# First mixer: the state's part taken out of the keys and values on VectorE and GpSimd, and one l2 normalisation for all context chunks

### Which function is being tuned?

```python
q = _l2norm(q) * HEAD_DIM ** -0.5          # x * rsqrt(sum(x^2) + eps), per token and head
k = _l2norm(k)
...
kb = kc * bc                               # keys times beta
a_mat = lower + jnp.eye(CHUNK)             # lower = strict part of (kb k^T) * decay
u = triangular_solve(a_mat, vc * bc)
w = triangular_solve(a_mat, kb * jnp.exp(gc)[..., None])
...
v_new = ui - einsum('bhck,bhkv->bhcv', wi, s)
o = einsum('bhck,bhkv->bhcv', qi * jnp.exp(gi)[..., None], s) + einsum('bhij,bhjv->bhiv', attn, v_new)
s = s * jnp.exp(g_last)[..., None] + einsum('bhck,bhcv->bhkv', ki * jnp.exp(g_last - gi)[..., None], v_new)
```

### What does the change do?

- `wT`, `nwT` and the product of `nwT` with the state go. For the samples, keys times state (`KS`) are multiplied during level 2; VectorE scales them by beta and decay during level 3 (`seen`), GpSimd subtracts them from the scaled values (`rest`), and one product with the inverse gives the new values. The context, whose state is zero, uses the scaled values as they are.
- The broadcast of the cumulated gates and that of beta reach PSUM by transposes of already cumulated values, where matmuls with a triangle or the identity were.
- For the context, all three mixers drop the products of the queries with the zero state, what is computed for them alone (decayed queries, decay factors), and the decay of the state; the clearing of the states goes too.
- For the context, the eight query and key chunks are squared as they come; two matmuls with ones, two Ln, two Exp and two products then normalise all of them behind chunk 11. The samples keep the norm of each chunk.
- Two of the gathers and dot products of context rows move from turn 2 to the next stages; four gathers now stand ahead of the subtraction in GpSimd's order.

The diff, cut to its core (the same edits for the zero state in the other two mixers are left out):

```diff
-              "rn": view(W0 + 3088, 2, TS), "vT": view(W0 + 4112, H, TS)}
+              "rn": view(W0 + 3088, 2, TS), "vT": view(W0 + 4112, H, TS), "sqP": view(W0 + 2064, 2 * H, P), "rnP": view(W0 + 3088, 2 * H, P)}
...
-            u |= {"kbe": u["rep"], "khat": u["brep"], "qg": u["eGR"], "DT": u["GRm"], "vn": u["X"], "nwT": u["Y"],
+            u |= {"seen": u["rep"], "khat": u["brep"], "qg": u["eGR"], "DT": u["GRm"], "vn": u["X"],
...
-        TURN_DOTS = (0, 0, 8, 12)
+        TURN_DOTS = (0, 0, 6, 12)
...
-        DOTS_AT = {"rtp": 44, "rt": 3, "rto": 12, "hgp": 4}
+        DOTS_AT = {"rtp": 44, "rt": 3, "rto": 14, "hgp": 4}
...
                         w(dnp.act, ("raw", i - 2))
-                    if 3 <= i < 3 + 2 * H:
+                    if s == "P":
+                        if i == 10:
+                            w(dnp.act, ("sq", 2 * H - 1))
+                            for half in (0, 1):
+                                dnp.pe.mark(mm(ps[6 + half][:, :], C["ones"], DN["sqP"][:, 4 * half:4 * half + 4, :].rearrange("p c t -> p (c t)"),
+                                               start=True, stop=True), ("nrm", half))
+                    elif 3 <= i < 3 + 2 * H:
...
                         for h in range(H):
-                            last = mm(U["ps"][0][:, h * P:(h + 1) * P], U["rep"][:, h, :], C[f"valid{d}"], start=True, stop=True)
+                            last = nc.tensor.transpose(U["ps"][0][:, h * P:(h + 1) * P], U["rep"][:, h, :], C["ident"])
                         dn.pe.mark(last, ("GR", d, n))
...
-                            last = mm(U["ps"][1][:, h * P:(h + 1) * P], U["brep"][:, h, :], C["ident"], start=True, stop=True)
+                            last = nc.tensor.transpose(U["ps"][1][:, h * P:(h + 1) * P], U["brep"][:, h, :], C["ident"])
...
                             dn_row(n, lv // 2)
+                        if lv == 2 and s == "S":
+                            for d in DIRS:
+                                U = DNU[d]
+                                w(dn.dve, ("khat", d, n))
+                                for h in range(H):
+                                    last = mm(U["ps"][3][:, h * P:(h + 1) * P], U["kst"][:, h, :], heads(states[:, 0, d, :])[:, h, :], start=True, stop=True)
+                                dn.pe.mark(last, ("KS", d, n))
                     for d in DIRS:
                         U = DNU[d]
-                        B = U["ps"]
                         w(dn.dve, ("XT", LEVELS - 1, d, n))
-                        w(dn.dve, ("kbe", d, n))
+                        w(dn.pool, ("vb" if s == "P" else "rest", d, n))
                         for h in range(H):
-                            last = mm(B[0][:, h * P:(h + 1) * P], U["kbe"][:, h, :], U["XT"][:, h, :], start=True, stop=True)
-                        dn.pe.mark(last, ("wT", d, n))
-                    for d in DIRS:
-                        U = DNU[d]
-                        B = U["ps"]
-                        w(dn.act, ("nwT", d, n))
-                        w(dn.pool, ("vb", d, n))
-                        for h in range(H):
-                            mm(B[1][:, h * P:(h + 1) * P], U["XT"][:, h, :], U["vb"][:, h, :], start=True, stop=False)
-                            last = mm(B[1][:, h * P:(h + 1) * P], U["nwT"][:, h, :], heads(states[:, 0, d, :])[:, h, :], start=False, stop=True)
+                            last = mm(U["ps"][1][:, h * P:(h + 1) * P], U["XT"][:, h, :], U["vb"][:, h, :], start=True, stop=True)
                         dn.pe.mark(last, ("vnew", d, n))
...
                         w(dn.act, ("vnew", d, n))
-                        w(dn.dve, ("qg", d, n))
+                        w(dn.dve, ("AT", d, n) if s == "P" else ("qg", d, n))
                         w(dn.dve, ("khat", d, n))
...
                     for h in range(H):
-                        mm(B[2][:, h * P:(h + 1) * P], U["AT"][:, h, :], v[:, h, :], start=True, stop=False)
-                        last = mm(B[2][:, h * P:(h + 1) * P], U["qg"][:, h, :], heads(states[:, m, d, :])[:, h, :], start=False, stop=True)
+                        last = mm(B[2][:, h * P:(h + 1) * P], U["AT"][:, h, :], v[:, h, :], start=True, stop=s == "P")
+                        if s == "S":
+                            last = mm(B[2][:, h * P:(h + 1) * P], U["qg"][:, h, :], heads(states[:, m, d, :])[:, h, :], start=False, stop=True)
                     st.pe.mark(last, ("O", d, n))
...
                     dnp.act.mark(fn(dst, DN["conv"][:, c % 2, 0:tn], ACT.Silu), ("silu", c))
+
+                def l2_scale_all():
+
+                    for half in (0, 1):
+                        w(dnp.pe, ("nrm", half))
+                        dnp.act.mark(fn(DN["rnP"][:, 4 * half:4 * half + 4, :], heads(ps[6 + half][:, :]), ACT.Ln, bias=NRM["eps"]), ("ln", half))
+                    for half in (0, 1):
+                        w(dnp.act, ("ln", half))
+                        dnp.act.mark(fn(DN["rnP"][:, 4 * half:4 * half + 4, :], DN["rnP"][:, 4 * half:4 * half + 4, :], ACT.Exp, scale=-0.5), ("rn", half))
...
                         silu_dn(c - 1)
-                        if c - 1 < 2 * H:
+                        if c - 1 < 2 * H and s == "P":
+                            w(dnp.act, ("silu", c - 1))
+                            dnp.act.mark(fn(DN["sqP"][:, c - 1, :], QK[:, c - 1, 0:tn], ACT.Square), ("sq", c - 1))
+                        elif c - 1 < 2 * H:
                             if c >= 3:
...
                             dnp.act.mark(fn(DN["sq"][:, (c - 1) % 2, 0:tn], QK[:, c - 1, 0:tn], ACT.Square), ("sq", c - 1))
-                    if 3 <= c < 3 + 2 * H:
+                    if 3 <= c < 3 + 2 * H and s == "S":
                         l2_scale(c - 3)
                 silu_dn(11)
+                if s == "P":
+                    l2_scale_all()
                 w(dnp.dve, ("gc", 1))
...
                     for d in DIRS:
-                        dn.act.mark(fn(DNU[d]["rep"], bc_last(dn_scalar("g", n, d, s), P), ACT.Copy), ("rep", d, n))
+                        if n:
+                            w(dn.pool, ("rest", d, n - 1))
+                        dn.act.mark(fn(DNU[d]["rep"], bc_last(dn_scalar("gc", n, d, s), P), ACT.Copy), ("rep", d, n))
...
                     for d in DIRS:
+                        if s == "P":
+                            continue
                         w(dn.dve, ("GRm", d, n))
...
                             dn.act.mark(fn(DNU[d]["Y"], heads(DNU[d]["ps"][0][:, :]), ACT.Copy), ("Y", lv, d, n))
-                    for d in DIRS:
-                        w(dn.pe, ("wT", d, n))
-                        dn.act.mark(fn(DNU[d]["nwT"], heads(DNU[d]["ps"][0][:, :]), ACT.Copy, scale=-1.0), ("nwT", d, n))
...
                     w(st.pe, ("O", d, n))
+                    if d and s == "P":
+                        w(st.dve, ("O", 0, n))
                     st.dve.mark(tt(o, o, heads(B[2][:, :]), ALU.add), ("O", d, n))
...
                     S = heads(states[:, m, d, :])
+                    if s == "P":
+                        st.dve.mark(v.tensor_copy(S, heads(B[3][:, :])), ("S", d, n))
+                        return
                     st.dve.mark(tt(S, S, bc_last(decay, P), ALU.mult), ("Sd", d, n))
...
                         dnp.dve.mark(last, ("tap", k, c) if k < CONV_K - 1 else ("conv", c))
-                    if 4 <= c < 4 + 2 * H:
+                    if 4 <= c < 4 + 2 * H and s == "S":
                         l2 = c - 4
...
                     prompt(routes, 7)
+                if s == "P":
+                    for half in (0, 1):
+                        q = QK[:, H * half:H * half + H, 0:tn]
+                        w(dnp.act, ("rn", half))
+                        dnp.dve.mark(stt(q, DN["rnP"][:, H * half:H * half + H, :], (QSCALE, 1.0)[half], q, ALU.mult, ALU.mult), ("l2", half))
                 w(dnp.act, "cum_copied")
...
                         w(dn.pe, ("ktok", d, n))
-                        dn.dve.mark(tt(U["kbe"], heads(U["ps"][3][:, :]), bc_last(dn_scalar("bEg", n, d, s), P), ALU.mult), ("kbe", d, n))
                         dn.dve.mark(tt(U["khat"], heads(U["ps"][3][:, :]), bc_last(dn_scalar("kdec", n, d, s), P), ALU.mult), ("khat", d, n))
...
                             dn.dve.mark(v.copy_predicated(U["XT"], bc_mid(level_mask[:, lv, 1 - d, :], H), heads(B[2][:, :])), ("XT", lv, d, n))
-                            if n > 2 or n == 2 and lv > 2:
+                            if n > 2 or n == 2 and lv > 3:
                                 prompt(dots0, 1)
-                            else:
+                            elif n < 2 or lv < 3:
                                 prompt(routes, 3)
+                        if lv == 3 and s == "S":
+                            for d in DIRS:
+                                U = DNU[d]
+                                w(dn.pe, ("KS", d, n))
```

(50 more changed lines are left out.)

### What did one profiled run look like?

The page is one execution under the profiler, slowest core; times in us unless marked ns, Lnnn a source line. Parts: engine busy times, 40 slices in busy tenths (PEclk is TensorE's granted clock), DMA queues, the critical chain, the costliest instruction groups (busy, mean ns, idle before and its releaser), DMA issues.

```text
span 6373.3 us, 56154 instructions
## 1 busy us (share of the span) xinstructions
PE 4533.3 (71%) x18943; PEld 2907.6 (46%) x18943; DVE 4297.5 (67%) x8613; ACT 1383.5 (22%) x2712; POOL 3223.9 (51%) x2860
## 2 busy tenths in 40 slices
PE   5888898988676629073577889989777594644628
PEld 3665865447453324031247748645656442221203
DVE  3236767667797686887533377678778768878672
ACT  4324321420101112010144253215200021111101
POOL 0010134326577777777720101343476776777775
PEclk8989999999888869586789999999888797777859
DMA  4353055539899999999962520554598999999998
GB/s 161 136 212 126 26 166 206 184 121 395 303 356 376 356 348 387 357 388 392 413 255 104 203 92 28 176 205 148 222 362 324 355 393 329 379 383 404 367 399 326
DMA packets 559867, 1731.03 MB, mean 272 GB/s; under 512 B 49114, under 2 KB 61552, under 8 KB 559400
## 3 DMA queue, kind: packets, MB, share of 16 engines
q0 software_dynamic: 368640, 1342.34, 55.5%
q1 hardware_dynamic: 190942, 385.09, 16.7%
HBM read 1713.52 MB, written 16.35 MB: 271 GB/s over the span
## 4 chain that ended last, share of the span: by engine, by line
PE 43%; POOL 18%; DVE 16%; DMA 9%; issue 8%; ACT 4%; SPq 0%; DVEq 0%; ACTq 0%; POOLq 0%
PE ps L1350 17%; POOL arena L2534 7%; PE ps L910 5%; POOL states L2534 5%; POOL slab L2534 3%; DVE arena L1988 3%; PE ps L885 3%; PE ps L919 2%; DMA arena<-in_peer_v,peer_idxs 2%; PE ps L1052 2%; PE ps L1269 2%; DMA states<-in_peer_v,peer_idxs 2%; DMA arena<-in_peer_u,peer_idxs 2%; PE ps L1064 1%; POOL hT L2534 1%
## 5 line engine op out<-in xcount | busy, mean ns | idle before, releaser
L2534 POOL DMA_INDIRECT arena<-in_peer_u,peer_idxs x614 | 743.3, 1211 | 521.9 <-DVE arena L1988 335.2
L1988 DVE CUSTOM_DVE_ANT_0 arena<-arena 128x1024 f32<-128x1024 f32 x614 | 748.2, 1226 | 115.0 <-DMA arena<-in_peer_u,peer_idxs 110.1
L2534 POOL DMA_INDIRECT arena<-in_peer_v,peer_idxs x522 | 569.7, 1091 | 324.6 <-DVE arena L2008 135.0
L1350 PE MATMUL ps<-states,arena 128*128 128x512 f32 x1008 | 459.8, 605 | 222.1 <-ACT arena L1718 211.2
L910 PE MATMUL ps<-hT,slab 128*128 128x512 f32 (+1 forms) x2048 | 590.8, 450 | 23.4 <-DVE arena L2282 11.6
L1350 PE MATMUL ps<-arena 128*128 128x512 f32 x1176 | 523.8, 594 | 7.3 <-DMA arena<-in_peer_v,peer_idxs 6.3
L2534 POOL DMA_INDIRECT states<-in_peer_v,peer_idxs x390 | 446.0, 1144 | 158.3 <-issue 85.2
L1718 ACT ACTIVATE arena<-consts,arena 128x128 f32<-128x128 f32 x768 | 302.4, 401 | 977.2 <-PE ps L1350 973.8
L1350 PE MATMUL ps<-slab,arena 128*128 128x512 f32 x552 | 247.5, 603 | 357.8 <-ACT arena L1718 355.8
L1269 PE MATMUL ps<-hT,slab 128*128 128x256 f32 (+1 forms) x2304 | 463.2, 356 | 21.3 <-DMA slab<-in_w_in 18.3
L2534 POOL DMA_INDIRECT states<-in_peer_u,peer_idxs x306 | 382.0, 1248 | 161.8 <-issue 76.9
(11 more groups left out here) (312 smaller groups left out, 9079.9 us busy)
## 6 DMA issues: line engine op xcount, KB each, us to landing
slab<-in_w_in SPq DMA_DIRECT2D x88, 2048.0 KB, 10.0
slab<-in_ada_w SPq DMA_DIRECT2D x23, 2048.0 KB, 8.0
arena<-in_w_branch SPq DMA_DIRECT2D x36, 1024.0 KB, 19.7
slab<-in_w_out SPq DMA_DIRECT2D x12, 2048.0 KB, 17.1
slab<-in_peer_wq SPq DMA_DIRECT2D x12, 2048.0 KB, 18.8
arena<-mod_scratch SPq DMA_DIRECT2D x30, 512.0 KB, 10.6
arena<-in_peer_u,peer_idxs POOLq DMA_INDIRECT x614, 6.3
arena<-in_peer_v,peer_idxs POOLq DMA_INDIRECT x522, 6.3
```

Source lines behind the costliest of these rows:

```text
L1350: last = mm(ps[4 + half][:, :], diag[i % DIAGS], row(e, 1, j)[:, 512 * half:512 * half + 512], start=(i == 0), stop=(j == PE_SLOTS[-1]))
L1988: v.tensor_tensor_reduce(out=row(e, 0, j), in0=row(e, 0, j), in1=h_block(e), scale=1.0, scalar=0.0, op0=ALU.mult, op1=ALU.add, accum_out=p ...
L2534: g_.indirect_dma_start(out=row(e, table, j), out_offset=None, in_=(u_rows, v_rows)[table], in_offset=bass.IndirectOffsetOnAxis(ap=PKU["id ...
```

### How fast was the old version?

| what | value |
|---|---|
| time, median of 3 | 6369.12 us (6356.46 to 6376.48) |
| profiled execution | 6375.07 us, its span 6373.3 us |
| TensorE matmul busy | 4533.3 us (71%) |
| VectorE busy | 4297.5 us (67%) |
| GpSimd busy | 3223.9 us (51%) |
| ScalarE busy | 1383.5 us (22%) |
| mean granted TensorE clock | 0.859 |
| stretch 640 to 800 us (sample turns, first layer) | TensorE 140.78, VectorE 121.61, ScalarE 53.83, GpSimd 21.08 us busy |
| stretch 4600 to 6370 us (second layer, mostly the expert step) | TensorE 1084.57, VectorE 1311.67, GpSimd 1297.85 us busy; DMA share 0.96 |

### What happened to the run time?

The kernel now needs 1.4% less time.

The new kernel takes 6277.72 us (median of 4, 6269.81 to 6323.66) against 6369.15 us; the ratio is 0.9863, 95% interval 0.9829 to 0.9898, so it is faster by 65 to 109 us, the median by 91. The profiled execution took 6280.94 us, its span 6279.1 us.

What follows compares the result with a forecast made beforehand. It took the mixer stages as serial, ScalarE pacing the context projection and TensorE the first-mixer turns; 40 us projection, 24 sample turns and 20 context turns sum to 84 us, giving 6285 us, 8 in 10 between 6245 and 6325.

Steps and rivals of the forecast that it cites:

- The projection: Context projection of each layer: two table loads replace some twenty, VectorE then sets the chunk; 20 us a layer, 40 in all.
- nine chunks: Context projection: chunks of 5.49 us fall to VectorE's 1.8 us with its waits (2.2 us), saving about 30 us a layer.
- the group at the end: End of the context projection: two loads, four 512-wide activations and two products cost some 6 us a layer.
- a late slab of weights: Context projection: the third weight slab may now come late, costing some 4 us a layer.
- The context turns: Context turns: wT and, in three mixers, zero-state products with their VectorE passes go; about 10 us a layer, 20 in all.
- The sample turns: First-mixer sample turns, where TensorE is the chain: 3 us saved a turn, 24 us for eight turns.
- fewer stalls for gathered rows: Sample turns: fewer stalls for the first gathered rows, counted within the 3 us a turn, without a size of its own.
- ahead of the next gates: First-mixer turn, last level to next gates: of 4.73 us sixteen matmuls stay, about 2 us, so 2.7 us go.
- the new product: Sample turns: the state product (keys times state) adds 1.8 us inside the levels.
- The transposes that replace matmuls for beta: First-mixer turn: transposes in place of 32 matmuls return perhaps 1 us.
- The sum, 84 us: Whole kernel: the savings of projection, sample turns and context turns together, half of it from the projection.
- The way to the other side: GpSimd's subtraction between gathers waits for late rows in turns 2 and 3, slabs come late: 6390 us; slower 0.03.

### Why was the prediction right, and which of its terms were not?

The main cause of the 91 us is the context projection, 43 us of it by the traces of the old and the new kernel: ScalarE no longer switches its function tables between SiLU, Ln and Exp for each of eight chunks. With the grouped norm alone in the old kernel the median fell by 62 us (by 42 us in the two projections themselves); with only the table switches put back into the new kernel, by Ln and Exp of one column each, it rose by 41 us and the first layer's first turn began within a microsecond of where it had been. The context's dropped products are the second cause, 37 us alone; the new form of the sample turns is the smallest, 22 us by the median alone with an interval from 13 to 38, and some 12 us in the traces of the old and the new kernel.

- **The projection, forecast at 40 us: right in mechanism; in size partly because its terms' errors cancel.** The trace of the old kernel showed three loads of 1.28 us in a chunk of 5.49 us and only 1.8 us of VectorE's work. After the change the chunk is 1.79 us, and the projections are 21.5 and 21.3 us shorter. The forecast let nine chunks save 30 us a layer; it was eight, and in the first layer they saved 26.4 (from the third to the eleventh SiLU 43.10 us, now 16.72). Against that stood 6 us for the group at the end and 4 us for a late slab of weights. The group takes 5.8 us (105.08 to 110.90 with its two products), but from the last SiLU to the first turn only 4.7 us were added (3.85, now 8.58), because a table load that stood there is no longer needed, and TensorE waited 0.8 us for the slab. One cost had no term: the group's sums of squares, 1.88 us of TensorE, stand ahead of the eleventh chunk, and ScalarE had that chunk 3.51 us behind the tenth instead of 1.79. The Trainium skill ("ScalarE: Activation LUTs", What ACT_TABLE_LOAD costs) puts a load at about 1283 ns and adds a drain of about 1380 ns for every switch. The load agrees with the trace's 1283 ns; the drain doesn't show here: in the new kernel a load begins at 107.66 us and the next instruction at 108.95, 1.29 us later, and the measurement decides.
- **The context turns, forecast at 20 us: right in direction, too small by almost half.** With these products alone left out, the context stages behind the projection gained 22 us in the first layer and 16 in the second. The forecast gave one figure, 10 us a layer, for all three mixers, without working out any of them. Each of the three gave 3.5 to 9 us. In each, eight products of queries with the state and a pass of VectorE for the state's decay are gone, and ahead of the second mixer eight Exps, 3.1 us busy, without which its turn begins 2.0 us sooner; what each of these is worth by itself was not measured.
- **The sample turns, forecast at 24 us: right in the turns, but half of it was lost behind them.** By the traces the turns gained 11.5 and 10.8 us, close to the forecast's 3 us a turn, and 5.5 and 4.4 us of that went again before the third mixer, so that some 12 us are left. The forecast counted fewer stalls for gathered rows in the turns and nothing for the stage to which two dot products of such rows were moved, where they wait for their rows again. With the two moved back, the third turn took 54.1 us instead of 51.4 and the stage that had received them became 6.9 us shorter; the turns then gained 8.0 and 8.6 us and kept 16 of it, and the whole kernel was as fast (0.9859 and 0.9863 of the old time). So by these traces the new form itself gave some 2 us a turn. Within a turn:
  - From the second direction's first product behind the last level to the output it went from 6.35 to 1.87 us. Of this, 3.6 us lie ahead of the next gates, where the forecast had 2.7: it let sixteen matmuls stay in a stretch in which only eight stand. The gates gave 0.9 us, and the new product costs 1.8 us in the levels.
  - The transposes that replace matmuls for beta saved nothing: TensorE's next work still begins 3.49 us after they do, as it did after the matmuls, because TensorE then waits longer for VectorE (2.46 us where it was 1.53).
  - In the last turn TensorE also waits 1.0 us for VectorE between two levels, and that turn gained 0.8 us in all.
  - The largest gain, 6.7 us, is in the third turn, where the old kernel's chain had a wait of 4.66 us for the first gathered rows. With the two dot products moved back it was still 4.1 us (58.2 to 54.1).
- **The sum, 84 us, is close because two errors cancel:** 17 us too little for the context turns, 12 too much for the sample turns by the traces. That is luck.
- **The way to the other side did not come.** It was that the subtraction on GpSimd would be held up by gathers. In the fourth turn it starts at 798.15 us, behind a wait for VectorE and not for rows, and takes 2.5 us; TensorE comes to use its result at 810.84 us, so it has 10 us to spare.

The rows behind these readings. The third and the eleventh SiLU, old kernel and new:

```profile
88.25 0.30 ACT L1436 ACTIVATE arena<-arena 128x128 f32<-128x128 f32 x1
131.35 0.31 ACT L1436 ACTIVATE arena<-arena 128x128 f32<-128x128 f32 x1
...
86.25 0.31 ACT L1440 ACTIVATE arena<-arena 128x128 f32<-128x128 f32 x1 [0.61 <-DVE arena L2154]
102.97 0.31 ACT L1440 ACTIVATE arena<-arena 128x128 f32<-128x128 f32 x1
```

TensorE's work behind beta's broadcast, old and new, the wait for rows in the old kernel's chain, and the subtraction and its use in the new kernel's fourth turn:

```profile
718.05 1.26 PE L1038 MATMUL ps<-consts,arena 128*128 128x128 f32 x8 [1.53 <-DVE arena L2172]
669.20 1.26 PE L1044 MATMUL ps<-consts,arena 128*128 128x128 f32 x8 [2.46 <-DVE arena L2206]
...
788.52 4.66 DMA arena<-in_peer_u,peer_idxs
...
798.15 2.50 POOL L2609 TENSOR_TENSOR arena<-arena 128x512 f32<-128x512 f32 x2 [6.68 <-DVE arena L2238]
810.84 1.16 PE L1086 MATMUL ps<-arena 128*128 128x128 f32 x8
```

The group of the projection's matmuls in the first 100 us of the new kernel (busy us, mean ns, idle time before them and what ended it) shows the wait for the slab:

```profile
L909 PE MATMUL ps<-hT,slab 128*128 128x128 f32 x171 | 22.2, 295 | 0.8 <-DMA slab<-in_w_in 0.8
```

The three parts alone add up to 1.79% where the whole gives 1.37%; the intervals (0.2 to 0.35% each) allow this, and whether the parts overlap is not settled.

### What carries over to other kernels?

Where an activation engine alternates between functions, count its table loads per chunk and compare them with the work of the engine next to it: three loads of 1.28 us against 1.8 us of VectorE's work showed both the gain and its limit. Dropping work whose input is known to be zero paid here in every stage that had it, small instructions ahead of a stage included, so price each stage by itself. A stage that gets faster because work was moved out of it has gained nothing until the receiving stage is read as well.

### What did the runs show of the hardware beyond that?

TensorE's clock fell in one turn of the new kernel. The windows around it (busy us and counts of TensorE, its weight loads, VectorE, ScalarE, GpSimd; granted clock, DMA share, GB/s):

```profile
665.00:669.00 4.00, 1.75 (x16) 1.50 (x15) 4.00 (x7) 1.25 (x3) 0.00 (x0) 1.00 0.01 2
669.00:675.00 6.00, 5.80 (x36) 5.62 (x37) 4.40 (x8) 0.80 (x2) 0.00 (x0) 0.72 0.00 0
675.00:681.00 6.00, 5.97 (x54) 5.78 (x53) 5.02 (x14) 1.52 (x3) 0.00 (x0) 1.00 0.00 0
```

The granted clock is 0.72 over 669 to 675 us, between full speed (2.4 GHz) and stretches at half (1.2 GHz), just after TensorE had stood 2.46 us for VectorE. Eight transposes took 1.83 us there, and 1.04 us in the next turn:

```profile
670.29 1.83 PE L1050 MATMUL ps<-consts,arena 128*128 128x128 f32 x8
...
723.75 1.04 PE L1050 MATMUL ps<-consts,arena 128*128 128x128 f32 x8
```

The next turn has the same wait (2.45 us) and keeps a clock of 1.00, so the wait alone doesn't explain it. From the work behind the wait to the first level's second product it took 5.40 us (669.20 to 674.60) against 4.36 in the next turn (722.66 to 727.02), so it cost some 1.0 us in one turn; its cause stays open.

A float32 matmul of 128 columns stands in the trace as two records and a transpose as one: the gates of both directions went from 1.79 us for sixteen records to 0.87 us (709.36 to 710.23) for eight.
